# The feed-forward products in two by two blocks, seven block products in place of eight

### What is the reference?

```python
        h = rmsnorm(x, g_pre_mlp[l]) * (1.0 + sc_m) + sh_m
        y = jnp.square(jax.nn.relu(h @ w_up[l])) @ w_down[l]
        x = x + gt_m * rmsnorm(y, g_post_mlp[l])
```

### Which lines change?

Up and down products are cut into 128 units: two halves of the tokens, four groups of 2048 hidden features, and in each group 8 up units (U) and 8 down units (D). A unit is a product of two by two blocks: two runs of 512 tokens, two halves of the inner dimension (1024), and two tiles of 128 output features. It takes seven block products of eight matmuls, numbered 1 to 7, and stands in for 64 matmuls of the kernel before. Their operands are sums of weight blocks (`weight_sum`), and sums of input blocks (`sum_in` for the input of the up part, `hid_sum` for the hidden features), both in bf16 on VectorE. Products 3 and 5, 4 and 2, and 1 and 7 accumulate into a bank each; the four results are put together from the banks by ScalarE (`m3`, `uv`), VectorE (`sum34`, `c11`, `c22`, `c12`) and GpSimd (`sum134`). Partial sums of y over the four groups stay in SBUF in f32. The weights are laid out anew outside the kernel, and the normed input of the second token half passes through memory (`h2s`). At the end y of the second half is scaled, gets the residual added (11 of 16 pieces of 1024 on VectorE, 5 on GpSimd) and is stored.

```diff
+                if t == NT - 1 and m == 9:
+                    for p in range(8):
+                        sum_in(dve, 0, "A", p)
+                if t == NT - 1 and m == 10:
+                    weight_sum(dve, 0, 3)
+                    weight_sum(dve, 0, 4)
+                    for p in range(4):
+                        sum_in(dve, 0, "B", p)
...
+    UNITS = [(kind, Tt, g, j) for Tt in range(2) for g in range(4) for kind in "UD" for j in range(8)]
+    NU = len(UNITS)
+    ORDER = (3, 4, 1, 5, 2, 6, 7)
+    OPERAND = {1: "A", 2: "C", 3: "11", 4: "22", 5: "B", 6: "21", 7: "12"}
+    raw = [B[f"raw{i}"] for i in range(2)]
+    ws = {i: B[f"ws{i}"] for i in (3, 4, 1, 6, 7)}
+    m3, sv, uv = B["m3"], B["sv"], B["uv"]
...
+    def sets(n):
+        b = 4 * (n % 2)
+        return {"Z": bank[b], "Y": bank[b + 1], "X": bank[b + 2], "W": bank[b + 3]}
+    def bank_of(n, i):
+        return sets(n)[{3: "Z", 5: "Z", 4: "Y", 2: "Y", 1: "X", 7: "X", 6: "W"}[i]]
+    def a_in(nm, p):
+        if nm == "11":
+            return mix[:, 2 * p, 0:TS]
+        if nm == "12":
+            return mix[:, 2 * p + 1, 0:TS]
+        if nm == "21":
+            return mix[:, 2 * p, TS:2 * TS]
+        if nm == "22":
+            return mix[:, 2 * p + 1, TS:2 * TS]
+        if nm == "A":
+            return mix[:, 2 * p, 2 * TS:3 * TS]
+        if nm == "B":
+            return mix[:, 2 * p + 1, 2 * TS:3 * TS]
+        return B["sC"][:, p, :]
...
+    def weight_sum(dve, n, i):
+        if n >= NU:
+            return
+        w = raw[n % 2]
+        for h in range(2):
+            dve.wait_ge(*at(f"raw{n % 2}{h}", n))
+        if n:
+            dve.wait_ge(*at("prod", n - 1, i))
+        a, b, op = {3: (B12, B22, ALU.subtract), 4: (B21, B11, ALU.subtract), 1: (B11, B22, ALU.add), 6: (B11, B12, ALU.add),
+                    7: (B21, B22, ALU.add)}[i]
+        dve.tensor_tensor(out=ws[i][:, :], in0=w[:, a, :], in1=w[:, b, :], op=op).then_inc(*up("wsum", n, i))
+    def load_raw(pool, n, h):
+        if n >= NU:
+            return
+        kind, Tt, g, j = UNITS[n]
+        src = T["wU"][8 * g + j, h] if kind == "U" else T["wD"][g, j, h]
+        dst = raw[n % 2][:, 2 * h:2 * h + 2, :].rearrange("p a w -> p (a w)")
+        pool.dma_start(out=dst, in_=src).then_inc(*up16(f"raw{n % 2}{h}", n))
...
+    def mlp_tensor(pe):
...
+            nm = OPERAND[i]
+            w = raw[n % 2][:, B22 if i == 5 else B11, :] if i in (2, 5) else ws[i]
...
+                rhs = a_in(nm, p) if kind == "U" else hid(nm, p)
+                ins = pe.matmul(bank_of(n, i)[:, :], lhsT=w[:, p * 128:p * 128 + 128], rhs=rhs, start=first and p == pairs[0], stop=end and p == pairs[-1], skip_group_check=i in (5, 2, 7))
...
+        def before(n, i):
+            if i == 5:
+                pe.wait_ge(*at("m3", n))
+            elif i == 2:
+                pe.wait_ge(*at("sum34", n))
+            elif i == 7:
+                pe.wait_ge(*at("wsum", n, 7))
+                pe.wait_ge(*at("m1", n))
...
+        for n, (kind, Tt, g, j) in enumerate(UNITS):
+            if kind == "D" and j == 0:
+                pe.wait_ge(*at("hid_sum", n - 2, "E"))
+                for i in (3, 4, 1, 6):
+                    bank_free(n, i)
+                    pe.wait_ge(*at("wsum", n, i))
+                    product(n, i, range(7), end=False)
+                for i, key in ((4, ("hidden", n - 1, "22")), (3, ("hidden", n - 1, "11")), (1, ("hid_sum", n - 1, "A")), (6, ("hid_sum", n - 1, "D"))):
+                    pe.wait_ge(*at(*key))
+                    product(n, i, (7,), begin=False)
+                for i, nm in ((5, "B"), (2, "C"), (7, "E")):
+                    pe.wait_ge(*at("hid_sum", n - 1, nm))
+                    before(n, i)
+                    product(n, i, range(8))
+                continue
+            for i in ORDER:
+                if i in (3, 4, 1, 6):
+                    bank_free(n, i)
+                    pe.wait_ge(*at("wsum", n, i))
+                before(n, i)
+                product(n, i, range(8))
+                if i == 6:
+                    extra(n)
...
+    def mlp_scalar(act, square):
+        def relu_square(n, ij, src, mid):
+            act.activation(out=mid[:, :], in_=src[:, :], func=AF.Relu).then_inc(*up("relu", n, ij))
+            act.wait_ge(*at("relu", n, ij))
+            act.activation(out=hid(ij, UNITS[n][3]), in_=mid[:, :], func=AF.Square).then_inc(*up("hidden", n, ij))
...
+            act.wait_ge(*at("prod", n, 3))
+            if n:
+                act.wait_ge(*(at("hidden", n - 1, "21") if UNITS[n - 1][0] == "U" else at("sum34", n - 1)))
+            act.activation(out=m3[:, :], in_=b["Z"][:, :], func=AF.Copy).then_inc(*up("m3", n))
+            act.wait_ge(*at("prod", n, 1))
+            if n:
+                act.wait_ge(*(at("relu", n - 1, "22") if UNITS[n - 1][0] == "U" else at("c22w", n - 1)))
+            act.activation(out=uv[:, :], in_=b["X"][:, :], func=AF.Copy).then_inc(*up("m1", n))
+            if kind == "U":
+                act.wait_ge(*at("prod", n, 5))
+                act.wait_ge(*at("sum34", n))
+                if (Tt, g, j) == (0, 0, 2):
+                    act.wait_ge(*at("h2st2", 3))
+                if Tt and g == 0 and j in (6, 7):
+                    act.wait_ge(*at("fin", 23))
+                relu_square(n, "12", b["Z"], m3)
+                act.wait_ge(*at("prod", n, 2))
+                act.wait_ge(*at("hidden", n, "12"))
+                relu_square(n, "21", b["Y"], m3)
+                act.wait_ge(*at("c22", n))
+                relu_square(n, "22", uv, b["W"])
+            elif g == 3:
+                if j == 0:
+                    act.wait_ge(*(at("fin", 31) if Tt else at("y2", 3, KC - 1)))
+                for ij in ("12", "21", "22"):
+                    tail_square(n, ij)
+            extra(n)
...
+    def mlp_vector(dve):
+        def c11(n):
+            u, b = UNITS[n], sets(n)
+            dve.wait_ge(*at("prod", n, 7))
+            if u[0] == "U":
+                o, acc = sv[:, :], sv[:, :]
+                dve.wait_ge(*at("relu", n, "12"))
+            elif u[2]:
+                o = acc = out_block(u, "11")
+                dve.wait_ge(*at("y_s", n))
+            else:
+                o, acc = out_block(u, "11"), sv[:, :]
+            dve.tensor_tensor(out=o, in0=b["X"][:, :], in1=acc, op=ALU.add).then_inc(*up("c11x", n))
+            dve.wait_ge(*at("c11x", n))
+            dve.tensor_tensor(out=o, in0=o, in1=b["Z"][:, :], op=ALU.subtract).then_inc(*up("c11", n))
+        def c22(n):
+            u, b = UNITS[n], sets(n)
+            dve.wait_ge(*at("prod", n, 6))
+            if u[0] == "U":
+                o, acc = uv[:, :], uv[:, :]
+                dve.wait_ge(*at("sum134", n))
+            elif u[2]:
+                o = acc = out_block(u, "22")
+                dve.wait_ge(*at("y_u", n))
+            else:
+                o, acc = out_block(u, "22"), uv[:, :]
+                dve.wait_ge(*at("sum134", n))
+            dve.tensor_tensor(out=o, in0=b["W"][:, :], in1=acc, op=ALU.add).then_inc(*up("c22w", n))
+            dve.wait_ge(*at("c22w", n))
+            if u[0] == "U":
+                dve.wait_ge(*at("relu", n, "21"))
+            dve.tensor_tensor(out=o, in0=o, in1=b["Y"][:, :], op=ALU.subtract).then_inc(*up("c22", n))
+        def c12(n, ij):
+            u, b = UNITS[n], sets(n)["Z" if ij == "12" else "Y"]
+            dve.wait_ge(*at("prod", n, 5 if ij == "12" else 2))
+            o = out_block(u, ij)
+            if u[2]:
+                dve.wait_ge(*at(f"c{ij}", n - 16))
+                dve.tensor_tensor(out=o, in0=b[:, :], in1=o, op=ALU.add).then_inc(*up(f"c{ij}", n))
+            else:
+                dve.tensor_copy(out=o, in_=b[:, :]).then_inc(*up(f"c{ij}", n))
+        def sum34(n):
+            dve.wait_ge(*at("prod", n, 4))
+            dve.wait_ge(*at("m3", n))
+            if n:
+                if UNITS[n - 1][0] == "U":
+                    dve.wait_ge(*at("relu", n - 1, "11"))
+                else:
+                    dve.wait_ge(*at("sum134", n - 1))
+                    dve.wait_ge(*at("c11x", n - 1))
+            dve.tensor_tensor(out=sv[:, :], in0=sets(n)["Y"][:, :], in1=m3[:, :], op=ALU.add).then_inc(*up("sum34", n))
+        def hid_sum(n, what):
+            j = UNITS[n][3]
+            o, a, b, op = {"A": ("A", "11", "22", ALU.add), "B": ("B", "11", "12", ALU.add), "C": ("C", "21", "22", ALU.add),
+                           "D": ("21", "21", "11", ALU.subtract), "E": ("12", "12", "22", ALU.subtract)}[what]
+            dve.wait_ge(*at("hidden", n, "22" if what == "C" else "11"))
+            if what in "DE":
+                dve.wait_ge(*at("hid_sum", n, "C" if what == "D" else "B"))
+            dve.tensor_tensor(out=hid(o, j), in0=hid(a, j), in1=hid(b, j), op=op).then_inc(*up("hid_sum", n, what))
...
+        for what in "BCDE":
+            if what == "B":
+                weight_sum(dve, 0, 1)
+            if what == "D":
```

(179 more changed lines are left out.)

550 lines of the change are left out of this document (189 added, 361 removed).

### What did one profiled run look like?

The page is one execution under the profiler, slowest core; times in us unless marked ns, Lnnn a source line. Parts: engine busy times, 40 slices in busy tenths (PEclk is TensorE's granted clock), DMA queues, the critical chain, the costliest instruction groups (busy, mean ns, idle before and its releaser), DMA issues.

```text
span 2985.5 us, 41170 instructions; the slowest of 8 cores (2978.4 to 2985.5 us)
## 1 busy us (share of the span) xinstructions
PE 2857.8 (96%) x15292; PEld 1390.1 (47%) x15292; DVE 942.4 (32%) x1510; ACT 774.5 (26%) x1276; POOL 451.5 (15%) x597
## 2 busy tenths in 40 slices
PE   3899999999999999999999999999999999999997
PEld 1456444664444444444444444444444444444446
DVE  1434664455555576431111000000333101111015
ACT  2213454655554355331111000000111000111112
POOL 1000000000001555300000111111000000000222
PEclk9999999999999999999999999999999999999999
DMA  9976665335444434544444455455788544444664
GB/s 214 203 120 133 102 108 94 61 71 91 85 73 86 127 128 154 129 76 75 76 78 78 89 97 97 92 99 108 160 183 194 95 74 76 77 78 78 119 143 148
DMA packets 107042, 326.07 MB, mean 109 GB/s; under 512 B 11584, under 2 KB 28224, under 8 KB 100448
## 3 DMA queue, kind: packets, MB, share of 16 engines
q0 software_dynamic: 58320, 211.97, 42.9%
q1 hardware_dynamic: 48528, 111.46, 11.3%
HBM read 493.32 MB, written 42.01 MB: 179 GB/s over the span
## 4 chain that ended last, share of the span: by engine, by line
PE 87%; DMA 4%; POOL 3%; DVE 2%; issue 2%; ACT 1%; DVEq 0%; another core or an unknown queue 0%; ACTq 0%; POOLq 0%; SPq 0%
PE bank L1606 30%; PE bank L1619 28%; PE bank L759 10%; PE bank L951 4%; PE bank L772 3%; DMA rmod<-wMA 3%; POOL acc L1445 2%; PE bank L892 2%; PE bank L873 2%; PE bank L893 2%; PE bank L1670 1%; PE bank L938 1%; DMA rsh<-wMB 1%; DVE bank L1311 1%; PE bank L844 1%
## 5 line engine op out<-in xcount | busy, mean ns | idle before, releaser
L1606 PE MATMUL bank<-mix,rung 128*128 128x512 bf16 x4096 | 885.0, 379 | 0.0
L1619 PE MATMUL bank<-a,rung 128*128 128x512 bf16 x3840 | 829.3, 379 | 0.0
L1606 PEld LDWEIGHTS bank<-mix,rung 128*128 128x128 bf16 x4096 | 400.8, 98 | 484.3 <-issue 1.7
L1619 PEld LDWEIGHTS bank<-a,rung 128*128 128x128 bf16 x3840 | 375.7, 98 | 453.1
L1682 ACT ACTIVATE a<-bank 128x512 bf16<-128x512 f32 x256 | 152.8, 597 | 912.8 <-DVE bank L1751 912.7
L1751 DVE TENSOR_SCALAR bank<-bank 128x512 f32<-128x512 f32 x256 | 166.0, 694 | 646.3 <-PE bank L1606 646.3
L759 PE MATMUL bank<-hT,ring 128*128 128x512 bf16 x1472 | 368.0, 379 | 1.9 <-DVE sq L1229 1.2
L1082 ACT ACTIVATE Pb<-bank,Ctok 128x512 bf16<-128x512 f32 (+1 forms) x320 | 193.4, 623 | 259.9 <-DVE bank L1311 251.9
L1445 POOL TENSOR_TENSOR acc<-acc,sq 128x512 f32<-128x512 f32 x172 | 218.0, 1267 | 196.8 <-ACT sq L1126 177.3
L951 PE MATMUL bank<-mix,WO 128*128 128x512 bf16 x1024 | 234.2, 383 | 6.4 <-DVE Y L1349 3.9
L759 PEld LDWEIGHTS bank<-hT,ring 128*128 128x128 bf16 x1472 | 139.3, 98 | 152.1 <-issue 7.5
(11 more groups left out here) (182 smaller groups left out, 1885.6 us busy)
## 6 DMA issues: line engine op xcount, KB each, us to landing
rung<-wU POOLq DMA_DIRECT2D x128, 512.0 KB, 5.2
rung<-wD POOLq DMA_DIRECT2D x124, 512.0 KB, 5.2
ring<-wMB POOLq DMA_DIRECT2D x64, 512.0 KB, 6.3
ring<-wA POOLq DMA_DIRECT2D x34, 512.0 KB, 6.2
Y<-xP SPq DMA_DIRECT2D x16, 1024.0 KB, 5.3
x1s<-Y SPq DMA_DIRECT2D x16, 1024.0 KB, 3.9
xstA<-xP SPq DMA_DIRECT2D x8, 1024.0 KB, 16.7
rmod<-wMA POOLq DMA_DIRECT2D x16, 512.0 KB, 22.8
```

What stands on the lines that cost most here:

```text
L1606: ins = pe.matmul(bank[b[hf]][:, :], lhsT=w[:, k * 128:k * 128 + 128], rhs=mix[:, k, c:c + TS], start=k == 0, stop=k == KC - 1)
L1619: ins = pe.matmul(bank[b[hf]][:, :], lhsT=w[:, i * 128:i * 128 + 128], rhs=aT[16 * (q - qs[0]) + i][:, hf * TS:hf * TS + TS], start=q == q ...
```

### How long did it take before?

| what | value |
|---|---|
| median of 3 runs | 2993.73 us (2990.44 to 2993.73) |
| the profiled execution, its own time | 2987.06 us |
| span of its slowest core | 2985.5 us |
| spans of all cores | 2978.4 to 2985.5 us |
| busy in the span: TensorE, VectorE, ScalarE, GpSimd | 2857.8, 942.4, 774.5, 451.5 us |
| granted TensorE clock, mean of the core | 0.996 |
| first and last matmul of the up blocks start | 1192.2 and 2742.5 us |
| one weight load of 512 KB, issue to landing (median) | 5.2 us |

### What was expected?

TensorE was taken to stay the limit in the feed-forward part. 221 us saved less 39 given back is 182 off 2993.7, giving 2812 us; with some bubbles 2820 us, range 2792 to 2872.

### Faster or slower?

Change in run time: -1.1%.

The changed kernel took 2958.49 and 2960.79 us, the kernel before 2990.44 to 2993.73 us: a ratio of 0.9887 (95% interval 0.9869 to 0.9905), some 34 us of the 221 that the missing matmuls are worth.

What follows compares the result with a forecast made beforehand.

Steps and rivals of the forecast that it cites:

- the same: Whole kernel: the outcome that its time would not change, given a chance of 0.01, against 0.95 for faster.
- 221 us less for the matmuls: Feed-forward part: one matmul in eight removed, 8192 to 7168 at 0.216 us, 1768 to 1547 us, all on the path.
- bf16 sums cheaper than f32, VectorE under the limit in a plain unit: VectorE, up unit: about 9 us with bf16 at twice the f32 rate, 13.0 at f32 price, against TensorE's 12.1.
- 8 us at the first unit: Start of the products: some 8 us given back where the first unit waits for operand sums.
- 15 us for shared units: Units where norms and group changes share VectorE with the units' own work: 15 us given back.
- 16 us of tail: After the last product: 6 us totals, 27 VectorE passes of 1.215 us and store, some 43 us against 27, 16 more.
- Slower through dependent operations in every unit: Every unit: VectorE takes 14.3 us through waits between dependent operations, kernel 3065 us; chance of slower 0.04.

### Why was the prediction right in its direction and wrong in its size?

**Forecast 2820 us (2792 to 2872), measured 2958.5.** The direction was right, the gain, 34 us or 1.1%, a fifth of the 174 forecast; that is nearer to "the same", which was given a chance of 0.01, than to what was expected.

**The main cause.** In units that carry work besides their own, VectorE and GpSimd hold each other up in SBUF and that work stands where TensorE waits for it; 119 us were lost there. The prediction set each engine's work in a unit against the 12.1 us of TensorE, one engine at a time, and gave 15 us for all the places where norms and other work share VectorE with the units. That is the step that failed. Measured from the first to the last product, 159 us were lost against 0.216 us a matmul, 12 of them in the first unit and 119 in three short stretches, units 1 to 6, 56 to 64 and 65 to 71, which hold that extra work. With the extra work cut to 16 of 512 columns these lost 24 us. Two things made it dear; with the place mended first, the first is worth some 60 us of the 119 and the second some 35:

- *VectorE and GpSimd do not work side by side on SBUF.* A weight sum takes 0.684 us alone and up to 3.12 us while GpSimd adds, a finishing operation (VectorE's scaling of y for its norm) 0.746 and up to 1.76; an addition with one operand in PSUM takes 0.68 beside GpSimd's adds as well. Set one engine behind the other, a unit in 57 to 63 needs 5 weight sums of 0.68, 6 input sums of 0.41 and 7 adds of 1.27, 14.8 us and not 12.1. With the extra work already moved to better places, cutting GpSimd's extra adds alone took the loss of the three stretches from 84 us to 24 to 27 on six of the eight cores (38 and 39 on the other two, at a lower granted clock), with all of VectorE's work in place; in units 56 to 64 VectorE's same 153 instructions went from 122.1 to 99.3 us. The Trainium skill says this in "SBUF — State Buffer", section "Who interferes with whom": a VectorE instruction with two SBUF inputs contends with a GpSimd instruction that reads SBUF, over a shared port that is an exclusive lock, and the order of issue decides who blocks. This case's traces agree, with the lengths above.
- *Place in the in-order streams.* Between the last product of a unit and the copy m3 that product 5 of the next unit waits for there is little to spare: products 3, 4 and 1 last 24 x 0.216 = 5.2 us, and c11, relu, square and m3, one behind the other, 2 x 0.69 + 3 x 0.6 = 3.2 us without the waits between them. The changed kernel puts VectorE's extra work just there, and puts squares that wait for GpSimd ahead of m3 on ScalarE. The same work moved to where VectorE is idle gave 2932.7 us, and with ScalarE's squares and GpSimd's adds of them one unit later 2916.5: some 22 us (the kernel before was 6 us faster beside these runs) and another 16.

Some 30% of the loss in these stretches (34 of 119 us) is not waiting but matmuls at a lower granted clock: in unit 67 TensorE waits 5.18 us, and the eight matmuls behind the wait, granted 0.50, which is 1.2 GHz and not 2.4, take 3.57 us instead of 1.73.

**Point by point.** *221 us less for the matmuls*: right; 7168 cost 0.216 us each wherever TensorE is fed, and the granted clock there is 1.00. *bf16 sums cheaper than f32, VectorE under the limit in a plain unit*: right; a sum of 1024 took 0.684 us where f32 has 1.215, and of 512 0.42 where f32 has 0.69, so a plain unit holds 9.0 us of VectorE (the forecast for an up unit was 8.3; its own terms at half price make 8.2), and units 7 to 55 and 72 to 119, 97 together, lost 16 us in all. The Trainium skill's "VectorE: DVE Perf Modes", section "The perf-mode tier table", has bf16 tensor_tensor in SBUF at twice the f32 rate. These traces have 1.8 times at 1024 columns and 1.7 at 512. *8 us at the first unit*: measured 12, the wait for the sums and the slow clock behind it (granted 0.79 in that unit). *15 us for shared units*: the step that failed; measured 119 in the three stretches and 12 in the last eight units, where squares of y are taken, and with the 16 of the plain units 147 (159 less the first unit). *16 us of tail*: measured 27 more than before (54.9 after the last product against 27.6); the 27 passes were counted at 1.215 us and GpSimd's five adds at nothing, but each of them holds up VectorE by 2 us, five times: the same cause. *Slower through dependent operations in every unit*: did not occur; plain units hardly waited.

Before, the products ran for 2957.85 - 1192.35 = 1765.5 us, so that 1548 are 217 less. 217 less 12, 147, 27 and 2 (the products begin 2 us later) is 29 us, the difference of the two profiled spans (2985.5 and 2956.8 us).

**What stays open.** How a stretch's loss divides between the engines' added times and their place is not settled exactly: with the orders moved, taking VectorE's extra work away alone was as good as taking GpSimd's in units 56 to 64 (9 to 10 us lost against 10 to 12), and less good in units 1 to 6 (16 to 17 against 5 to 7, on cores at a like granted clock) and 65 to 71 (12 to 17 against 8 to 14). So in units 56 to 64 GpSimd's adds cost little by themselves; in the other two GpSimd may also simply be late with the sums that VectorE waits for, and no run separates that from the two engines' holding each other up. Another home for the finishing's root, in PSUM as before, was not tried: all eight banks are in use.

### What carries over to other kernels?

When a change moves work from a full engine to idle ones, add up VectorE's operations with both operands in SBUF and GpSimd's adds in SBUF as if one engine did them, and do it for each stretch with its extra work, not for the plain unit. The sum points to the stretches at risk and not to the size of the loss: with VectorE's extra work cut, units 57 to 63 still came to 13.5 us by it, and 18 us were expected to be lost where 9 to 10 were. Then look for the shortest wait that runs from one unit into the next, and keep extra work off it in every in-order stream. An operand left in PSUM kept an operation of VectorE free of GpSimd here (673 to 693 ns beside 96 adds).

### What did the runs show of the hardware that was not expected?

The slowing looks like a wait for the other's whole instruction and not like a shared rate. VectorE's addition of 1.22 us that met GpSimd's add of 1024 columns took 3.17 and ended 1.1 us behind it, while the product by the root that was under way when the add began kept its 1.22; short input sums of 0.41 us took 1.48 each when adds of 1.27 us ran beside them. GpSimd pays as well: its residual add of 512 columns took 1.6 to 1.7 us beside VectorE's finishing and mostly 1.26 where that was cut to 16 columns, and its add of 1024 columns 3.19 us where it had taken 2.37 in the kernel before. VectorE's additions with one operand in PSUM were untouched by 96 simultaneous adds (673 to 693 ns).
